# Hybrid decoder layer: sample attention written out in one row of page groups, a joined rope product, keys on three queues, low-rank inputs in the heads phase

## The diff under test

Sample attention is no longer a loop: all batches are written out, with constants for semaphores and for the place in the page table. Groups are numbered through, k = 9 b + g, and the transposes of group k + 1 come before the products of group k across the border of two batches too. The products of head pairs (`pairs`) and the copies behind them (`outputs`, which now multiply by the gate) come one group later, behind the first group of the next batch. The rope scores of four pages are one product of 64 columns for each page side by side, started before the latents' scores are added. The key chain is cut into two halves (pages 0 to 15 and 16 to 32); the first half of batch 0 is DVE's, the others are POOL's. Keys are issued by three queues. Subtraction, exponential and P·V's wait go by halves. The page table is loaded first, and loads have semaphores by their use. RWKV's tables are loaded by POOL in batch 3. The low-rank phase is gone: its work stands in slots 3 to 7 (DVE), 10 (ACT) and 12 (SP, a store to `wa_d` in DRAM) of the heads phase, and RWKV's phase loads it back in two parts. The diff, cut to its core:

```diff
@@ prep_phase: SP, before and in its slots @@
+                sp.dma_start(raw[:], zT[20, :, 0:T + 1]).then_inc(raw_in, 16)
...
+                def low_rank(i, u, n):
+                    if i == 12:
+                        sp.wait_ge(lo_done, 1)
+                        sp.dma_start(wa_d, wa[:]).then_inc(wa_stored, 16)
@@ prep_phase: ACT, last in slot 10 @@
+                        act.wait_ge(lo_mixed, 5)
+                        nc.scalar.activation(wa[0:64], wa[0:64], ACT.Tanh).then_inc(lo_done, 1)
@@ prep_phase: DVE, last in slots 3 to 7, 512 tokens each (64 in slot 7) @@
+                    tt(dst, old, new, ALU.subtract).then_inc(lo_diff, 1)
+                    v.wait_ge(lo_diff, q + 1)
+                    nc.vector.scalar_tensor_tensor(out=dst, in0=dst, scalar=mu[:], in1=new, op0=ALU.mult, op1=ALU.add).then_inc(lo_mixed, 1)
@@ sample_attention_phase @@
+        HALVES = [(0, 16), (16, NK)]
+        def keys_free(eng, b):
+            if b >= 2:
+                eng.wait_ge(kr_ready, kr_count(b - 2, 1))
+        ACT_KEYS = {0: [*range(0, 8), *range(16, 24)], 1: [*range(8, 16), *range(24, 32)]}
+        POOL_KEYS = {0: [*range(8, 16), *range(24, NK)], 1: [*range(0, 8), *range(16, 24), NPG]}
+        act_keys = lambda b: ACT_KEYS.get(b, [13, 14, 15, 28, 29, 30, 31, NPG])
+        pool_keys = lambda b: POOL_KEYS.get(b, [*range(8, 13), *range(24, 28)])
+        sp_keys = lambda b: [] if b < 2 else [*range(0, 8), *range(16, 24)]
@@ SP @@
+                sp.dma_start(pt[:], A["page_table"].rearrange("b n -> (b n)").rearrange("(a n) -> a n", a=1)).then_inc(pt_in, 16)
...
+                for b in range(DB):
+                    keys_free(sp, b)
+                    load_keys(sp, b, sp_keys(b), kp_in)
+                    if b >= 2:
+                        sp.wait_ge(pv_done, b - 1)
+                    for g in range(NK):
+                        load_page(sp, b, g, ck[:, b % 2, :, 0:KVR], ckv_pool, O["s_ckv"], ck_in[b % 2][g // 4])
@@ POOL @@
+                load_keys(g, 0, pool_keys(0), kp_in_g)
...
+                for b in range(DB):
+                    for h in range(2):
+                        if b == 0 and h == 0:
+                            continue
...
+                        key_chain(g, link, b, h).then_inc(kr_ready, 1)
+                    if b + 1 < DB:
+                        keys_free(g, b + 1)
+                        load_keys(g, b + 1, pool_keys(b + 1), kp_in_g)
+                    if b == 3:
+                        tables.load(g, A)
@@ PE @@
-                    for q, page in enumerate(pages[g]):
-                        pe.wait_ge(squared, b * NK + page + 1)
-                        nc.tensor.matmul(kn[page % 3][:], ckT[:, r, q], wuk[:], start=True, stop=True).then_inc(kn_done, 1)
-                        nc.tensor.matmul(scp[r][:, q], ckT[:, r, q], qabs[:, ds(b, 1)].rearrange("p a n -> p (a n)"), start=True, stop=False)
-                        last = nc.tensor.matmul(scp[r][:, q], kpT[:, r], qpe4[:, q, ds(b, 1)].rearrange("p a n -> p (a n)"),
-                                                start=False, stop=True)
+                    nc.tensor.matmul(scp[r][:, 0:m], kpT[:, r], qpe4[:, 0:m, b], start=True, stop=False)
+                    for q, page in enumerate(pages[g]):
+                        n = b * NK + page
+                        if n >= 3:
+                            pe.wait_ge(squared, n - 2)
+                        nc.tensor.matmul(kn[n % 3][:], ckT[:, r, q], wuk[:], start=True, stop=True).then_inc(kn_done, 1)
+                        last = nc.tensor.matmul(scp[r][:, q], ckT[:, r, q], qabs[:, b], start=False, stop=(q == m - 1))
+                turn(0)
+                for b in range(DB + 1):
+                    for g in range(NG):
+                        k = b * NG + g
+                        if b < DB:
+                            if k + 1 < DB * NG:
+                                turn(k + 1)
+                            products(k)
+                        if b:
+                            soft(b - 1, g)
+                        if b >= 2 and g == 0:
+                            pairs(b - 2)
+                pairs(DB - 1)
@@ ACT, behind copies, squares and soft of each group @@
+                        for h, (lo, hi) in enumerate(HALVES):
+                            act.wait_ge(sub_ready, 2 * b + h + 1)
+                            nc.scalar.activation(sc[:, u, lo:hi], sc[:, u, lo:hi], ACT.Exp).then_inc(exp_ready, 1)
...
+                            load_keys(act, b + 1, keys[each * g:each * g + each], kp_in)
@@ DVE @@
+                nc.vector.memset(qpe4[:], 0.0).then_inc(q_zero, 1)
+                keys_loaded(v, 0, 0)
+                key_chain(nc.vector, Chain(v, first_chain), 0, 0).then_inc(kr_first, 1)
@@ rwkv_phase @@
+                sp.dma_start(wa[:, 0:W], wa_d[:, 0:W]).then_inc(wa_in[0], 16)
+                act.dma_start(wa[:, W:], wa_d[:, W:]).then_inc(wa_in[1], 16)
```

More of the change, by code:

```diff
@@ L1122, in sample_attention_phase @@
         pages = [list(range(4 * g, min(4 * g + 4, NK))) for g in range(NG)]
[L1124 to L1146, removed]
@@ L1148, in has_soft, with half_of, kr_count, load_page @@
-        def has_soft(s):
-            return not (isinstance(s, int) and s == 0)
+        HALVES = [(0, 16), (16, NK)]
+        GH = 4
+        NU = DB // 2
+        def half_of(page):
+            return int(page >= HALVES[1][0])
+        def kr_count(b, h):
+            return 2 * b + h
+        def load_page(eng, b, g, dst, pool, new, sem):
+            if g == NPG:
+                eng.dma_start(dst[0:TS, NPG], new[0, b]).then_inc(sem, 16)
+            else:
+                page = eng.value_load(pt[0:1, b * NPG + g:b * NPG + g + 1], min_val=0, max_val=pool.shape[0] - 1)
+                eng.dma_start(dst[:, g], pool[ds(page, 1)].rearrange("a p r -> (a p) r")).then_inc(sem, 16)
@@ new lines, in sample_attention_phase, with keys_loaded @@
+        act_keys = lambda b: ACT_KEYS.get(b, [13, 14, 15, 28, 29, 30, 31, NPG])
+        pool_keys = lambda b: POOL_KEYS.get(b, [*range(8, 13), *range(24, 28)])
+        sp_keys = lambda b: [] if b < 2 else [*range(0, 8), *range(16, 24)]
+        def keys_loaded(eng, b, h):
+            turns = range(b % 2, b + 1, 2)
+            by_pool = sum(half_of(g) == h for t in turns for g in pool_keys(t))
+            by_rest = sum(half_of(g) == h for t in turns for g in act_keys(t) + sp_keys(t))
+            eng.wait_ge(kp_in_g[b % 2][h], 16 * by_pool)
+            eng.wait_ge(kp_in[b % 2][h], 16 * by_rest)
@@ L1275, in soft @@
                     if g == 6:
-                        pe.wait_ge(exp_ready, b + 1)
-                        for page in range(NK):
-                            last = nc.tensor.matmul(mi[0:HQ, 0:KVR + 1], sc[:, u, page], ck[:, u, page], start=(page == 0), stop=(page == NK - 1))
+                        pe.wait_ge(sub_ready, 2 * b + 2)
+                        for h, (lo, hi) in enumerate(HALVES):
+                            pe.wait_ge(exp_ready, 2 * b + h + 1)
+                            for page in range(lo, hi):
+                                last = nc.tensor.matmul(mi[0:HQ, 0:KVR + 1], sc[:, u, page], ck[:, u, page], start=(page == 0), stop=(page == NK - 1))
                         last.then_inc(pv_done, 1)
@@ L1353, in _ @@
                                                    gk[:], None, ALU.mult)
-                for q in range(4):
-                    rows = slice(32 * q, 32 * q + 32)
-                    if q == 0:
-                        v.wait_ge(const_set, 3)
-                        v.wait_ge(w_in, 16 * 12)
-                    last = nc.vector.tensor_copy(qpe4[rows, q].rearrange("p b (h t) -> p b h t", h=H),
-                                                 qpe[rows].rearrange("p h (b t) -> p b h t", b=DB))
                 last.then_inc(setup_done, 1)
@@ L1431 @@
+                for b in range(DB + 1):
+                    for g in range(NG):
+                        if b < DB:
+                            if g == 0 and b >= 2:
+                                v.wait_ge(pv_done, b - 1)
+                            sums(b * NG + g)
+                        if b:
+                            soft(b - 1, g)
+                        if b >= 2 and g == 0:
+                            outputs(b - 2)
+                outputs(DB - 1)
 C = 64
@@ L1805, in lora_products @@
                     col = 4 * W if c is None else c * W
+                    first = isinstance(n, int) and n == 0
+                    pe.wait_ge(wa_in[0 if first else 1], 16)
                     pe.wait_ge(*raw_in[u].now(j))
```

411 lines of the change are left out of this document (198 added, 213 removed).

## The program it belongs to

```python
def mla_keys(ckv, kpe, cos, sin, w_ukv, g_kn):
    kv = jnp.einsum('btr,rhd->bthd', ckv, w_ukv)
    k = jnp.concatenate([kv[..., :NOPE_DIM], jnp.broadcast_to(kpe[:, :, None, :], (B, T, MLA_HEADS, ROPE_DIM)).astype(kv.dtype)], axis=-1)
    k = rms_norm(k, g_kn)
    k = jnp.concatenate([k[..., :NOPE_DIM], apply_rope(k[..., NOPE_DIM:], cos, sin)], axis=-1)
    return k, kv[..., NOPE_DIM:]
# per page: s = q . k * SCALE, then softmax over all pages, o = p . v, times silu(c_g) at the end
```

## The kernel as it stood

| | |
|---|---|
| median of 3 runs | 4426.09 us (4424.46 to 4426.53) |
| the profiled execution | 4428.46 us, its span 4426.9 us |
| PE busy | 4059.1 us, 92% of the span |
| DVE, ACT, POOL busy | 1684.3, 1205.8, 411.7 us |
| mean granted clock of PE | 0.958 |

### Profiler output for the unedited kernel

One profiled execution on the slowest core, in us unless ns is written; L12 is line 12 of the kernel. 1 busy time (PEld: TensorE's weight loads), 2 busy tenths in 40 slices (PEclk: granted clock), 3 DMA queues, 4 the chain that ended last, 5 costly groups with the idle time before them and its releaser, 6 DMA issues. The chain is left out here.

```text
span 4426.9 us, 81224 instructions
## 1 busy us (share of the span) xinstructions
PE 4059.1 (92%) x32317; PEld 2657.0 (60%) x32317; DVE 1684.3 (38%) x3085; ACT 1205.8 (27%) x2591; POOL 411.7 (9%) x578
## 2 busy tenths in 40 slices
PE   8999999999799995999948888887799999999999
PEld 4555555555466663666637777776455545555774
DVE  4540000046566662455547776776211111111110
ACT  4330000035455552445424434444100000000000
POOL 0000000000000003555200111111000000000000
PEclk9999999999899997999979999998899999999999
DMA  3101211123421102111110111111331221122221
GB/s 106 34 31 62 93 58 60 54 62 97 102 58 35 38 11 74 27 38 42 39 41 28 41 34 36 41 27 22 95 94 52 93 71 50 50 72 83 71 66 39
DMA packets 317859, 246.41 MB, mean 56 GB/s; under 512 B 80690, under 2 KB 288872, under 8 KB 311606
## 3 DMA queue, kind: packets, MB, share of 16 engines
q1 hardware_dynamic: 295766, 195.45, 15.6%
q0 software_dynamic: 18480, 44.47, 3.1%
q10 hardware_dynamic: 3248, 1.43, 0.1%
HBM read 177.09 MB, written 64.18 MB: 55 GB/s over the span
## 5 line engine op out<-in xcount | busy, mean ns | idle before, releaser
L242 PE MATMUL z_acc<-hT,z_wt 128*128 128x424 f32 (+1 forms) x2320 | 826.5, 518 | 0.0
L2496 PE MATMUL m_gp<-hT,m_wg 128*128 128x384 f32 (+1 forms) x2304 | 707.7, 461 | 15.7 <-DMA m_wg<-in_w_oa 15.7
L242 PEld LDWEIGHTS z_acc<-hT,z_wt 128*128 128x128 f32 x2320 | 440.8, 190 | 378.6 <-issue 378.5
L2496 PEld LDWEIGHTS m_gp<-hT,m_wg 128*128 128x128 f32 x2304 | 429.1, 191 | 271.9 <-DMA m_wg<-in_w_oa 15.9
L2538 ACT ACTIVATE m_sg<-m_gp 128x384 f32<-128x384 f32 (+1 forms) x144 | 66.7, 463 | 1126.7 <-PE m_gp L2496 1126.7
L2503 PE MATMUL m_op<-m_o,m_wg 128*128 128x384 f32 (+1 forms) x1152 | 364.4, 459 | 0.0
L1261 PE MATMUL s_kn<-s_wuk,s_ckT 128*128 128x512 f32 x528 | 295.9, 643 | 13.4 <-DVE s_sc L1373 9.7
L884 PE MATMUL a_S<-a_kh,a_qh 96*128 96x512 f32 (+3 forms) x640 | 292.7, 542 | 13.3 <-DMA a_kh<-kT 13.3
L2503 PEld LDWEIGHTS m_op<-m_o,m_wg 128*128 128x128 f32 x1152 | 214.3, 190 | 127.2
L2551 DVE SCALAR_TENSOR_TENSOR m_sg<-m_sg,m_op 128x384 f32<-128x384 f32 x96 | 50.0, 521 | 590.9 <-PE m_op L2503 590.9
L1370 DVE TENSOR_REDUCE s_ssk<-s_sq 128x32 f32<-128x2048 f32 (+1 forms) x72 | 151.6, 2105 | 241.9 <-ACT s_sq L1326 241.9
(11 more groups left out here) (397 smaller groups left out, 5698.1 us busy)
## 6 DMA issues: line engine op xcount, KB each, us to landing
m_wg<-in_w_in SPq DMA_DIRECT2D x72, 512.0 KB, 4.0
zT<-z_st SPq DMA_DIRECT2D x21, 1056.5 KB, 5.9
s_ck<-in_cache_ckv SPq DMA_DIRECT2D x256, 64.0 KB, 1.8
z_wt<-in_w_in SPq DMA_DIRECT2D x29, 512.0 KB, 4.1
r_raw<-zT SPq DMA_DIRECT2D x48, 256.5 KB, 2.9
m_xb<-in_x_prompt POOLq DMA_DIRECT2D x16, 512.0 KB, 4.9
out_y_p<-m_yb POOLq DMA_DIRECT2D x16, 512.0 KB, 3.0
qT<-p_qkT SPq DMA_DIRECT2D x16, 384.0 KB, 3.3
```

The lines of the kernel that those rows point to most:

```text
L242: last = nc.tensor.matmul(acc[c][:, 0:tn], wt[:, u, k], hT[:, k, t0:t0 + tn], start=(k == 0), stop=(k == KD - 1))
L2496: last = mm(gp[i % 2][:, 0:tn], wg[:, w % NWT, q], hT[:, q, t0:t0 + tn], start=(q == 0), stop=(q == KD - 1))
```

## Forecast, written ahead of the run

Inside a group of sample attention PE was taken as the bound, with waits that also lower its clock. Terms -22.6 - 13.3 - 12.0 + 0.9 - 4.5 - 16.4 = -67.9 off the median 4426.1 gave 4358 us, range 4328 to 4390.

## Timing with the edit

The kernel now needs 1.7% less time.

The changed kernel takes **4347.4 us** (median of 4 runs, 4339.7 to 4356.4) where the kernel before took 4425.3 (4 runs) beside it: ratio 0.983, 95% interval 0.9811 to 0.985, so 78 us or 1.7% faster. Five more runs of the same code gave 4349.1 and 0.9829 (0.9816 to 0.9842). The forecast was 4358, the range 4328 to 4390.

What follows compares the result with a forecast made beforehand.

Steps and rivals of the forecast that it cites:

- The start: Sample attention's start: page table first and key chain split let PE start at 1716.3; -22.6 us, bounds -20 and -27.
- Row 0: PE's first transposes to batch 1's third ones: 53 us instead of 66.3, groups of 5.25; -13.3, bounds -16 and -8.
- Bodies: Seven stretches from third transposes to the end of P·V: 44.2 us instead of 44.97; -12.0 in all, bounds -19 and -4.
- rival 1: Mid-row in sample attention: the wait of 2.7 us lowers the clock there too; saving -49, time 4377; chance 0.22.
- Boundaries: Six stretches from the end of P·V to the next row's third transposes: 19.9 us against 19.75; +0.9, bounds -16 and +6.
- Tail and low-rank inputs: After the last P·V: shorter last sums and overlapped halves, -4.5 us; low-rank stage removed, hidden in the heads phase, -16.4.
- rival 2: Between rows: the clock holds, since products break the idle time in two; -68 - 16, time 4342; chance 0.13.
- Rival 3: Sample attention rows: DVE's softmax and POOL's half chains collide, some 4 us each; saving -40, time 4386; chance 0.07.
- rival 4: Heads phase: it pays 12 us for the low-rank work moved into it; time 4370; chance 0.05.
- rival 5: SP's queue becomes the bound; at 1.46 us per issue the 68 are given back, at 1.5 time 4440; chance 0.03.

Runs made afterwards that it cites:

- experiment 5: Changed kernel with POOL's small constants made ahead of its wait for the page table: 4344.5 us (ratio 0.9823 to the kernel before).
- experiment 4: Changed kernel with no keys issued by ACT from batch 2 on, POOL taking its eight: 4347.1 us (ratio 0.9839 to the kernel before).
- experiment 3: Two kernels: the kernel before with only the low-rank inputs moved, 4408.2 us; the changed sample attention with the old low-rank stage and RWKV phase, 4368.7 us.
- experiment 2: Changed kernel with the rope product again one of 64 columns per page: 4359.8 us (ratio 0.9851 to the kernel before).
- experiment 6: Changed kernel with POOL issuing four of the first eight latent pages from batch 2 on: 4315.8 us (ratio 0.976 to the kernel before).
- experiment 8: Changed kernel with PE's waits for latents filled by 8 and 16 unused identity transposes: 4333.6 us (ratio 0.9799 to the kernel before).

## Review

### Why the prediction was right, and where its steps were off

*The start* (-22.6, measured -24.9): the order of what PE waits for was right (POOL's last constant, DVE's chain in by then). All of it came 2.3 us sooner, since POOL's first issue stood at 1694.1 and not at 1696.3; experiment 5 shows the step behind it.

*Row 0* (-13.3, measured -11.6): groups of 5.26, as forecast. The 8.9 for the first two groups, still at the lower clock, was 9.9, and the change to batch 1 holds a wait of 1.11 that the sum did not have.

*Bodies* (-12.0, measured -6.0): **one term was too dear, "PE's fourth page of that group waits for it: I take 7.0".** The last group before P·V takes 6.42, against 6.32 before; experiment 4 shows that ACT's key issue is hidden behind the table load. That was 0.6 too dear in six rows. Against it stands the larger miss, which the sum left to rival 1: the longer wait of 2.7 in mid-row does take the clock down, in four rows, 6.8 us. Without that the bodies would all be 43.92, 0.3 under the forecast 44.2 (mid-row is 14.2 and not 14.0), and batch 6 lost its delay as said.

*Boundaries* (+0.9, measured -10.1): the wait was the right one, and this is the largest miss of the sum. **Its size was off: "the clock should fall as it does now".** It falls for 3.4 us and not 6.8, costs 1.7 instead of 2.7, and in one boundary of six not at all: 1.3 on the mean. The second latents are in 10.5 us after P·V on the mean, not 11.0, with waits of about 0.9 and 2.3, not 1.5 and 2.5. Together these are the 1.8 by which a boundary was forecast too long.

*Tail and low-rank inputs* (-20.9, measured -21.6): both terms, 4.6 and 16.4, came out in experiment 3, and the heads phase paid nothing.

So rivals 1 and 2 were each half true, with opposite signs: the clock fell in mid-row (four of seven, not all), and half of it held between rows. Neither gave its time. Rival 3 was a real mechanism in the wrong kernel, rival 4 did not come, and rival 5 was far off, with SP at 1.10 per issue in rows of 62 to 64 us (its price counted seven rows, but SP issues keys in six). Of the 10.6 us between 4358 and the median 6.2 stand in the table (boundaries and start 13.3 better, bodies and row 0 7.7 worse, the tail 0.7 better); the rest is less than the RWKV phase varies. That misses of 13.3 and 7.7 had opposite signs is luck: the waits and their order were right, what the clock makes of them was not.

The rule weighed in the prediction, of the Trainium skill (TensorE: Matmul & The Clock Gate, The mechanism), that a weight load overlaps a running matmul only where the row group differs, would have made a group 0.6 shorter. It is 0.46 in the profile after and in experiment 2, as the rows of before had it. (The same section also has a load go ahead that targets the background weight buffer, and that is nearer to these rows.)

Left open: why the clock falls in mid-row in some rows and not in others after equal waits (1.03 and 1.63: four of seven here and in experiment 4, none in experiment 6, the last four in experiment 8). It speaks for the moment at which a wait falls, and not for its length alone, that the slow rows are the same ones in the three profiles in which the same sample attention starts within 1 us (the changed kernel's two and the second kernel of experiment 3), and others in experiment 4, which starts 4 us earlier; no run moved the start alone. Left open too is what makes the RWKV phase vary by up to 18 us between profiles.

### To carry to other kernels

Price a wait of TensorE with the clock behind it, and look at the next waits too: late latents, 3.2 us of waits per row in six rows, cost 31 us in all, and with them went the slow stretches in mid-row as well; with the waits in mid-row went most of those behind the latents. When an engine issues a DMA per page, ask what its sequencer does at that moment: beside a table load or an idle stretch of POOL the issue was free, ahead of the first transposes it was the bound. And where an engine is busy for half of the time but waited for, as DVE was, reorder its queue before making its work cheaper: one moved maximum was worth three times the cheaper rope product.

### What the runs showed of the hardware

- Waits of the same length leave the clock alone in one row and halve it for 3.4 us in another (1.00 and 0.53 in the windows above). Between rows the slow stretch was 3.4 us long, and 6.8 in the kernel before.
- Work without a result (24 transposes of the identity per row) kept the clock up where PE would have idled, and made five boundaries of six 1.6 to 1.7 us shorter; the sixth had not been slow.
- A DVE instruction of 0.22 us took 1.85 beside a POOL instruction, and ended with it. DVE's subtraction, one of whose inputs is in PSUM, ran beside POOL's half chain in the changed kernel in 2.41 for its two halves, against 2.34 for the undivided one of experiment 3.
- The same RWKV code took 830 to 848 us from one profile to another, while sample attention's parts, counted from its first transposes, repeated to 0.1 us in two profiles of one kernel: differences under 10 us are better read from positions than from totals.
